# Gate bias products over 128 rows in place of 36

## What was changed

The picking matrix, the raw bias buffer and the split bias buffer are declared with 128 partitions. The picking matrix is loaded and copied in all its 128 rows (the host's array has them already, zero from row 36 on). The clearing of `bg_raw`, the copy to `bg_split` and the bias product name whole buffers, so their lines are unchanged and now go over 128 rows; addresses are unchanged.

```diff
-        bg_raw = place("bg_raw", [36, COLS])
+        bg_raw = place("bg_raw", [P, COLS])
...
-        bg_split = place("bg_split", [36, COLS], F32R, at=spot[0] - 2048)
+        bg_split = place("bg_split", [P, COLS], F32R, at=spot[0] - 2048)
...
-        pick = place("pick", [36, 4, P], F32R)
+        pick = place("pick", [P, 4, P], F32R)
...
-            sp.dma_start(proj[0:36, 0, 0:4 * P], io["pick"][0:36, :]).then_inc(pick_in, 16)
+            sp.dma_start(proj[:, 0, 0:4 * P], io["pick"]).then_inc(pick_in, 16)
...
-                    act.activation(pick[:, :, :], proj[0:36, 0, 0:4 * P].rearrange("p (b n) -> p b n", b=4), ACT.Copy).then_inc(pick_ready, 1)
+                    act.activation(pick[:, :, :], proj[:, 0, 0:4 * P].rearrange("p (b n) -> p b n", b=4), ACT.Copy).then_inc(pick_ready, 1)
```

## The program it belongs to

```python
def merge_branches(h, outs, w_branch, w_gate, b_gate, w_out):
    b, L = h.shape[:2]
    br = jnp.stack([o.reshape(b, L, BR_W) for o in outs], axis=2)
    proj = jnp.einsum('blnc,ncd->blnd', br, w_branch)
    gate = jax.nn.sigmoid(h @ w_gate + b_gate).reshape(b, L, N_BRANCH, D_MODEL)
    return jnp.einsum('blnd,blnd->bld', gate, proj) @ w_out
```

## Where the time went without the edit

| | before |
|---|---|
| time, median of 3 runs | 2593.29 us (2590.43 to 2600.92) |
| span of the profiled execution | 2589.3 us |
| PE busy | 2455.9 us, 95% |
| DVE busy | 2048.2 us, 79% |
| ACT busy | 1287.3 us, 50% |
| DMA, mean over the span | 270 GB/s |
| DMA, first of 40 slices | 368 GB/s |

### One profiled run, no edit

One profiled execution on the slowest core, in us unless ns is written; L12 is line 12 of the kernel. 1 busy time (PEld: TensorE's weight loads), 2 busy tenths in 40 slices (PEclk: granted clock), 3 DMA queues, 4 the chain that ended last, 5 costly groups with the idle time before them and its releaser, 6 DMA issues. The chain is left out here.

```text
span 2589.3 us, 34055 instructions
## 1 busy us (share of the span) xinstructions
PE 2455.9 (95%) x11866; PEld 1936.6 (75%) x11867; DVE 2048.2 (79%) x2670; ACT 1287.3 (50%) x1810; POOL 8.2 (0%) x16
## 2 busy tenths in 40 slices
PE   5699989999999999999999998899999999899997
PEld 2488756888888876788777885688888888677876
DVE  1499545888888885799989975588888888589998
ACT  2244244443443434688776434444434343477876
POOL 0000000000000000000000000000000000000000
PEclk8799998999999999999999999899999999999999
DMA  9988775876767658799877877387676676289986
GB/s 368 369 305 293 270 301 211 310 244 229 256 218 261 235 189 310 290 359 369 327 291 263 293 244 252 117 308 252 222 256 240 233 250 204 101 287 344 374 307 233
DMA packets 116660, 698.36 MB, mean 270 GB/s; under 512 B 24876, under 2 KB 30924, under 8 KB 33712
## 3 DMA queue, kind: packets, MB, share of 16 engines
q1 hardware_dynamic: 115792, 695.42, 74.1%
q10 hardware_dynamic: 736, 1.11, 0.1%
HBM read 691.97 MB, written 4.52 MB: 269 GB/s over the span
## 5 line engine op out<-in xcount | busy, mean ns | idle before, releaser
L598 ACT ACTIVATE high_w<-raw_w 128x1024 fp32r<-128x1024 f32 x900 | 938.5, 1054 | 769.2 <-PE bank L1692 669.3
L1019 DVE TENSOR_TENSOR low_w<-raw_w,high_w 128x1024 fp32r<-128x1024 f32 x900 | 1071.4, 1210 | 156.8 <-ACT high_w L598 150.3
L1690 PE MATMUL bank<-high_w,in_high 128*128 128x512 f32 (+1 forms) x1600 | 624.1, 390 | 14.5 <-DVE low_w L1019 11.7
L1691 PE MATMUL bank<-low_w,in_high 128*128 128x512 f32 (+1 forms) x1600 | 619.2, 387 | 0.0
L1692 PE MATMUL bank<-high_w,in_low 128*128 128x512 f32 (+1 forms) x1600 | 618.8, 387 | 0.0
L1690 PEld LDWEIGHTS bank<-high_w,in_high 128*128 128x128 f32 x1600 | 302.3, 189 | 89.0 <-issue 27.5
L1048 DVE SCALAR_TENSOR_TENSOR gate_mod_acc<-gate_mod_w,cond,gate_mod_acc 128x512 f32<-128x512 f32 x480 | 339.5, 749 | 23.2 <-issue 2.3
L1692 PEld LDWEIGHTS bank<-high_w,in_low 128*128 128x128 f32 x1600 | 302.4, 189 | 61.3
L1691 PEld LDWEIGHTS bank<-low_w,in_high 128*128 128x128 f32 x1600 | 302.5, 189 | 59.3
L2117 PE MATMUL bank<-high_w,win_high 128*128 128x512 f32 x512 | 205.3, 401 | 4.1 <-DVE win_low L1535 2.7
L2118 PE MATMUL bank<-low_w,win_high 128*128 128x512 f32 x512 | 201.3, 393 | 2.1 <-issue 2.1
(11 more groups left out here) (252 smaller groups left out, 2605.2 us busy)
## 6 DMA issues: line engine op xcount, KB each, us to landing
raw_w<-in_w_gate SPq DMA_DIRECT2D x128, 1024.0 KB, 5.0
raw_w<-in_w_exp_gate_up SPq DMA_DIRECT2D x128, 1024.0 KB, 6.2
mod_w<-in_w_mod SPq DMA_DIRECT2D x96, 1024.0 KB, 7.0
raw_w<-in_w_in SPq DMA_DIRECT2D x64, 1024.0 KB, 5.7
gate_mod_w<-in_w_mod SPq DMA_DIRECT2D x64, 1024.0 KB, 7.2
raw_w<-in_w_exp_down SPq DMA_DIRECT2D x64, 1024.0 KB, 5.8
in_mod_w<-in_w_mod SPq DMA_DIRECT2D x32, 1024.0 KB, 7.4
raw_w<-in_w_branch SPq DMA_DIRECT2D x32, 1024.0 KB, 6.1
```

The costliest lines, as they stand in the source:

```text
L598: act.activation(high_w[:, part, ks, 0:width], raw_w[:, slot, ks, 0:width], ACT.Copy).then_inc(high_ready, 1)
L1019: dve.tensor_tensor(low_w[:, part, ks, 0:width], raw_w[:, slot, ks, 0:width], high_w[:, part, ks, 0:width].bitcast(F32), ALU.subtract).the ...
L1690: pe.matmul(out, highs[:, kk, t, :], high_w[:, part, k, 0:width], start=start, stop=False)
L1691: pe.matmul(out, highs[:, kk, t, :], low_w[:, part, k, 0:width], start=False, stop=False)
```

## Expected

The prediction took TensorE to bound the merge-gate rounds, so steps lost around bias pairs go straight into the time. Its sum was 2593.3 - 12.8 + 0.5 = 2581 us, with a range of 2575 to 2592 us.

## Timing with the edit

| | before | after |
|---|---|---|
| time, median | 2592.89 us (4 runs, 2590.43 to 2600.92) | 2572.11 us (4 runs, 2570.21 to 2573.97) |
| profiled execution: own time, span | span 2589.3 us | 2573.97 us, span 2572.2 us |
| PE busy | 2455.9 us | 2441.8 us |
| both gate stages, first bias product to the stage's end | 1033.8 us | 1020.9 us |
| the rest of the span | 1555.5 us | 1551.3 us |

The account below looks back on a forecast made before the run.

Parts of the forecast that it names:

- TensorE bounds the gate stages: Four merge-gate rounds of each layer: TensorE busy 449.79 of 450 and 524.37 of 525 us, so losses between products add time.
- the excess of 0.40 us a pair: Around each bias pair in the gate rounds: five steps take 1.55 us instead of 1.15; 32 pairs give 12.8 us.
- copies and clearing cost the same over more partitions: Copies and clearing of the bias operands: more partitions at the same length, side by side, off the bounding engine; no cost.
- the wider transfer at the start: Start's transfer of the picking matrix: 92 more rows of 2 KB, some 0.19 MB, adding about 0.5 us at 368 GB/s.
- The rival: At bias pairs: gap from the operands' weight switch, nothing won, first weights delayed, about 2594 us; no separate chance given.
- the base of the sum: Whole kernel before the change: 2593.3 us, from which 12.8 us were taken and to which 0.5 us were added.
- within 0.5%: Whole kernel's time: chance 0.49 of staying within 0.5%, against 0.46 for faster and 0.05 for slower by over 0.5%.

## Afterwards

### Why the gain in the gate stages was right and the time fell below the range

The main cause of the measured outcome is the product's row count. With the bias product alone put back to 36 rows, and every buffer, load and copy left wide, the kernel took 2587.2 us, the time of the kernel before (ratio 0.9993, 0.9978 to 1.0008), and its gate stages went back from 1020.9 to 1033.9 us. Between 64 and 65 rows nearly all of the cost goes: 1033.9 us of gate stages with 64, 1021.9 us with 65. This cause explains the gate stages' 12.9 us of the 20.8 us measured at first, and of the 15.3 us measured when both kernels were timed again (2572.7 against 2588.0 us).

- Forecast: TensorE bounds the gate stages, so what it loses between products goes into the time. Right. It was busy 510.2 of 510.4 us after the change as well, and the stages became shorter by about the removed steps, with no new wait.
- Forecast: the excess of 0.40 us a pair is the price of going from one row count to another and back, 12.8 us for 32 pairs. Right in size: the two stages lost 6.5 and 6.4 us, 12.9 in all. Too wide as a rule: around products over 65 rows among products over 128 the steps are ordinary, around those over 64 the excess is there in full. And the price is for the visit, the way to narrow products and back: with the same 64 products over 36 rows put in 64 places instead of 32 pairs the stages grew by 11.4 us.
- Forecast: copies and clearing cost the same over more partitions. Right: the clearing took 485 ns and the copy of the picking matrix 612 ns before, 485 and 614 after.
- Forecast: the wider transfer at the start adds 0.5 us. Not seen. The copy that waits for it started at 107.0 us before and at 107.1 us after; four more traces with the wide transfer have it at 102.0 to 106.8 us, one more with the narrow transfer at 104.5 us. Half a microsecond could not be told from this spread.
- The rival, that the gap comes from the operands' switch and not from their rows, is out: the changed kernel still switches operands, and its steps are 0.23 us.
- The step that failed is the base of the sum, 2593.3 us, and the range drawn around it. The base was a median of three executions, taken as if it were fixed, and the low end of the range lay only 6 us under the sum. The kernel before took 2588.5 us in 27 later executions, from 2582 to 2597 us, and 2588.0 us in 11 more, so the base was about 4.8 us too high, the luck of a small draw. The mechanism held. Of the 20.8 us measured, 12.9 lie in the gate stages and 7.9 outside, and most of the latter is the high base. The base is also the larger part of the 8.9 us between the forecast of 2581 us and the 2572.1 us measured; 0.5 us is the transfer that was not seen, 0.1 us the gate stages. The remaining 3.5 us lie outside the gate stages, where the prediction had put no term and no allowance for spread.
- The chances: "within 0.5%" was put slightly ahead, at 0.49 against 0.46 for faster. Measured was 0.77% faster (0.57 to 0.98%), the second of the two. The gate stages' 12.9 us are 0.50% of the time, so what lies outside them decided between the two: in this the forecast had no ground for either.

What stays open are those last 3.5 us. The mean granted clock was 0.967 over the 27 executions of the kernel before, 0.968 and 0.969 in the two timings of the changed kernel; at the slope of 1.65 us for each 0.001, found within the kernels, this is some 1.7 us in the first timing and 3.5 us in the second (an estimate). Why the changed kernel's executions were granted slightly more is not shown: chance, or stages that start at another moment. It doesn't go with the row count alone, since the kernel with a product over 65 rows had the lowest mean, 0.9665.

### What to carry to other kernels

Where TensorE is the bound, look at the distance between starts around every product whose row count differs from its neighbours'. A visit to products over 36 or 64 rows among full ones cost 0.40 us here, nearly two ordinary steps of 0.23 us, and filling the operands with zero rows beyond row 64 took the cost away at no price that a run showed; where narrow products can't be widened, put them side by side, since the price is for each visit. And before a range is drawn for a change of half a per cent, take the spread of the kernel's own executions, here some 15 us, into it, and compare their mean granted clocks too.

### What the runs showed that was not expected

The boundary is sharp: with 64 rows the gate stages take 12 us more than with 65 rows. The wider products did not lower the clock of their stages: it was 1.00 through both gate stages before and after. And a stage outside the gates with the same work, the second layer's attention, took 85.2 to 91.6 us in the traces, the longer the lower its granted clock (0.87 to 0.78).
